# Two prompt convolutions computed in the combining stage, and value pages issued ahead of chunk stores

### What does this kernel compute?

```python
b_c, c_c, h_c, q, k, v, logf, q_m = split_proj(rmsnorm(xp, norm1_g), w_in, b_f)
u = c_c * h_c
y_conv = b_c * causal_conv(pad(u, 2 rows), conv_w, SEQ)      # 3 taps, 256 columns
y_fox  = fox_prompt(q, k, v, logf)                           # 8 heads of 64, causal
y_mem  = mem_attention(q_m, mk, mv)                          # 4 heads of 64, 256 memory rows
y = concat([normalize(y_conv), normalize(y_fox), normalize(y_mem)])
xp = xp + (y * out_norm_g) @ w_out
# the samples: fox_sample(...) sums softmax weights times the value pages of cache_v
```

### Which lines change?

The attention keeps the convolutions of tiles 0 and 1; those of tiles 2 and 3 move to the combining stage, whose loop runs them by the same code as the others. In SyncE's program the pages of a slot now stand ahead of the store of a chunk output, and that store stands two slots later (six after the chunk's end instead of four).

```diff
-CONVS = 4
+CONVS = 2
...
-    conv_load = {k: page_slot(AHEAD) + at for k, at in enumerate((-4, -2, 4, 8))}
-    conv_save = {k: page_slot(AHEAD) + at for k, at in ((1, 6), (2, 13), (3, 17))}
+    conv_load = {k: page_slot(AHEAD) + at for k, at in enumerate((-4, -2))}
+    conv_save = {k: page_slot(AHEAD) + at for k, at in ((1, 6),)}
...
-                    if k < 2:
-                        sp.wait_ge(s.added, AHEAD - 1 + k)
-                    elif k == 2:
-                        sp.wait_ge(s.conved, 1)
-                    else:
-                        sp.wait_ge(s.conv_out, 16 * (k - 2))
+                    sp.wait_ge(s.added, AHEAD - 1 + k)
...
-                    u = ended_at(n - 4)
+                    while done < PGROUPS * DB and page_slot(done) <= n:
+                        pages(done)
+                        done += 1
+                    u = ended_at(n - 6)
                     if u:
...
                         sp.dma_start(scratch.samp_fox[b:b + 1, :], a.row[0:1, b % 2, :]).then_inc(row_stored[b % 2], 16)
-                    while done < PGROUPS * DB and page_slot(done) <= n:
-                        pages(done)
-                        done += 1
...
-                        if all(ended_at(n - 4) != u for n in range(SLOTS_ALL)):
+                        if all(ended_at(n - 6) != u for n in range(SLOTS_ALL)):
...
-                for k in range(2, CONVS):
-                    conv(k)
                 for step, (m0, m1) in enumerate(((0, 2), (2, 3))):
...
                     pool.wait_ge(s.conv_step, steps + 4)
-                    pool.wait_ge(s.normed, k - 3)
+                    if k > 3:
+                        pool.wait_ge(s.normed, k - 3)
                     pool.tensor_tensor(y[k % 3][:, 0:CW], total_u[:], gate[:, k % 2, :], ALU.mult).then_inc(s.conv, 1)
```

### What did one profiled run look like?

How to read it: one execution, slowest core, us unless ns; L and a number is a source line. 1 busy time by engine, 2 the same in 40 slices (tenths; PEclk the granted TensorE clock), 3 DMA queues, 4 the chain that set the end, 5 groups by cost and what they waited for, 6 DMA issues and landing times. The chain is left out here.

```text
span 2740.6 us, 42301 instructions
## 1 busy us (share of the span) xinstructions
PE 2617.3 (96%) x14729; PEld 2370.1 (86%) x14729; DVE 1942.4 (71%) x2560; ACT 1167.7 (43%) x2020; POOL 1709.7 (62%) x971
## 2 busy tenths in 40 slices
PE   8999999889999999799979999999999999999998
PEld 7999898877777778677879998999989997888887
DVE  5366687488888888666478788878787775455664
ACT  4222321377777778533343334333433332222243
POOL 3486697499999999565556765666656660222232
PEclk9999999999999999999989999999999999999999
DMA  6588898566677677775634443544335636745564
GB/s 208 172 264 251 268 303 290 167 179 179 175 188 192 180 189 193 226 235 193 192 118 142 128 130 102 162 135 130 119 103 136 178 104 196 253 169 170 186 227 139
DMA packets 470725, 498.17 MB, mean 182 GB/s; under 512 B 171995, under 2 KB 359318, under 8 KB 469482
## 3 DMA queue, kind: packets, MB, share of 16 engines
q1 hardware_dynamic: 449730, 469.97, 57.2%
q10 hardware_dynamic: 20496, 24.45, 2.6%
q0 software_dynamic: 288, 1.05, 0.1%
HBM read 398.07 MB, written 94.16 MB: 180 GB/s over the span
## 5 line engine op out<-in xcount | busy, mean ns | idle before, releaser
L2622 PE MATMUL ps_gate_up<-h_hi,w_hi 128*128 128x344 f32 (+1 forms) x1848 | 595.0, 322 | 24.3 <-DVE h_lo L2512 13.0
L2624 PE MATMUL ps_gate_up<-h_hi,w_lo 128*128 128x344 f32 (+1 forms) x1848 | 595.0, 322 | 0.0
L2623 PE MATMUL ps_gate_up<-h_lo,w_hi 128*128 128x344 f32 (+1 forms) x1848 | 594.5, 322 | 0.0
L2622 PEld LDWEIGHTS ps_gate_up<-h_hi,w_hi 128*128 128x128 f32 x1848 | 350.8, 190 | 27.4 <-DVE h_lo L2512 15.1
L2623 PEld LDWEIGHTS ps_gate_up<-h_lo,w_hi 128*128 128x128 f32 x1848 | 351.2, 190 | 0.0
L2624 PEld LDWEIGHTS ps_gate_up<-h_hi,w_lo 128*128 128x128 f32 x1848 | 351.0, 190 | 0.0
L878 PE MATMUL ps_proj<-w_hi,h_hi 128*128 128x428 f32 (+1 forms) x800 | 288.8, 361 | 5.6 <-ACT proj_out L602 5.6
L879 PE MATMUL ps_proj<-w_lo,h_hi 128*128 128x428 f32 (+1 forms) x800 | 285.2, 357 | 0.0
L880 PE MATMUL ps_proj<-w_hi,h_lo 128*128 128x428 f32 (+1 forms) x800 | 284.6, 356 | 0.0
L2399 POOL TENSOR_TENSOR stock<-common 128x512 f32<-128x512 f32 x65 | 103.9, 1598 | 251.8 <-DVE w_lo L2497 236.8
L1604 DVE TENSOR_TENSOR p_lo<-ps_turned,p_hi 128x512 fp32r<-128x512 f32 (+1 forms) x352 | 210.4, 614 | 61.9 <-ACT p_hi L1491 59.4
(11 more groups left out here) (349 smaller groups left out, 6581.7 us busy)
## 6 DMA issues: line engine op xcount, KB each, us to landing
stock<-in_cache_k SPq DMA_DIRECT2D x192, 256.0 KB, 3.5
common<-in_cache_v SPq DMA_DIRECT2D x172, 256.0 KB, 3.0
stock<-act_combined SPq DMA_DIRECT2D x56, 704.0 KB, 4.3
common<-in_w_gate SPq DMA_DIRECT2D x33, 1024.0 KB, 5.2
common<-in_w_up SPq DMA_DIRECT2D x33, 1024.0 KB
common<-in_w_down SPq DMA_DIRECT2D x44, 512.0 KB, 6.0
page_v<-in_cache_v SPq DMA_DIRECT2D x84, 256.0 KB, 3.0
common<-in_w_in SPq DMA_DIRECT2D x44, 428.0 KB, 4.8
```

What stands on the lines that cost most here:

```text
L2622: pe.matmul(acc, a_hi, h_hi[:, m, d, 0:n], start=d == 0, stop=False)
L2623: pe.matmul(acc, a_hi, h_lo[:, m, d, 0:n], start=False, stop=False)
L2624: mm = pe.matmul(acc, a_lo, h_hi[:, m, d, 0:n], start=False, stop=d == H - 1)
```

### How fast was the old version?

| what | value |
|---|---|
| median of three runs | 2738.39 us (2738.0 to 2744.03) |
| the profiled execution, its own time | 2742.38 us |
| its span in the profile | 2740.6 us |
| busy share of the span: TensorE, VectorE, GpSimd, ScalarE | 96%, 71%, 62%, 43% |
| GpSimd busy from 700 to 800 us (attention) | 98.19 us of 100 |
| TensorE busy from 700 to 800 us | 93.75 us of 100 |
| TensorE busy from 1120 to 1140 us, its granted clock | 9.26 us of 20, 0.66 |
| TensorE busy from 1160 to 1180 us (combining stage) | 19.17 us of 20 |
| GpSimd's waits for value pages in the attention | 16.9 and 2.3 us |

### Faster or slower?

About level: a run takes 0.32% more time than it did.

The changed kernel took 2750.65 us (median of seven runs, 2748.47 to 2755.68); the kernel before, in seven runs, took 2744.03 us (2738.0 to 2751.63). The ratio is 1.0032, with a 95% interval of 1.0019 to 1.0045: slower by 5 to 12 us.

A forecast was written before the change was run, and what follows sets the result against it. The prediction took SyncE's queue, not arithmetic, to set the attention's end, and in-order TensorE to bound the combining stage. 2738.4 less 7 (attention's end) plus 9 (opening) gave about 2740 us, 2732 to 2748 at eight in ten.

The forecast's parts named there:

- the price of that opening: Combining stage's opening: tile 2's convolution delays its transposes, so about 9 us of TensorE time are lost.
- The attention's end, forecast 6 to 7.5 us sooner: End of the attention: SyncE's queue no longer stops for convolutions 2 and 3; last store near 1117.5, stage end 6 to 7.5 us earlier.
- One of the two parts of the forecast: Attention's end: VectorE's 2.27 and 2.00 us waits for held-up stores vanish, so the attention's matmuls end about 2 us sooner.
- Pages first fill about 7 us of GpSimd's gaps: Attention's main part: issuing pages first fills about 7 us of GpSimd's gaps; counted as nothing, since GpSimd doesn't set its end.
- Tile 2's transposes 32 to 34 us into the combining stage: Combining stage's opening: late loads, convolution, roots and normalisation make tile 2's transposes start at 32 to 34 us, before at 23.6.
- About 9 us lost by it: Combining stage: tile 2's later transposes cost in-order, nearly always busy TensorE about 9 us.
- Not given back; later tiles have room: Combining stage after tile 2: the about 9 us lost are not recovered, and later tiles' convolutions add no loss.
- The sum and the range: Whole kernel: 2738.4 less 7 plus 9 is about 2740 us; 2732 to 2748 at eight in ten.
- The way to end slower: Combining stage's opening: crowded DMA queues, tile 2's inputs five us later, tile 3's convolution delays residual's root; loss 17 us, time 2748.
- the likeliest case: Combining stage's opening: tile 2's inputs and convolution weights, issued 11 to 13 us after its start, land near 17 to 19.

### Why was the prediction wrong?

The main cause of the measured outcome: the convolutions of tiles 2 and 3, moved to the opening of the combining stage, make that opening 12.4 us longer (from its first transpose to the normalisation of tile 5: 69.58 us against 57.17), while the attention's end gets only 6.3 us shorter (3.94 us against 10.28 from the last chunk output to the next stage). That leaves 6.1 us; the medians differ by 6.6, the ratio of 1.0032 makes it 8.8 (0.0032 of 2744.03). With the convolutions alone moved, and SyncE's order left as it was, the kernel took 1.0026 times the time before; with the order alone changed, 1.000; with the two convolutions computed nowhere, 0.9973.

The step that failed is the price of that opening: the prediction took 9 us for it, the lateness of tile 2's transposes alone, and 12.4 were measured: 9.9 us of lateness, and 2.6 us more behind it, where TensorE ran at half clock.

- **The attention's end, forecast 6 to 7.5 us sooner.** Right in kind, and the size came out with some luck: SyncE no longer waited for the convolutions, and the end took 6.3 us less in the changed kernel (5.3 us less with the two convolutions computed nowhere). One of the two parts of the forecast was not there: VectorE's waits of 2.27 and 2.00 us at the last outputs were read as waits for late stores, and they came back unchanged (2.27 and 2.00). The attention's matmuls did not end 2 us sooner by them.
- **Pages first fill about 7 us of GpSimd's gaps, which count for nothing in the main part.** The gaps were not filled: GpSimd waited 19.2 us for value pages before, 18.6 with the order alone changed and 19.6 in the changed kernel. That nothing is gained in the main part fits: with only the order changed it took 546.20 us, against 546.35. In the changed kernel's profiled execution it was 5.8 us longer (552.12 us). That is no fixed cost of the change, for two kernels with the same attention program, one without the two convolutions and one that took their operands from memory at hand, needed 545.08 and 544.90. Whether long executions come more often with the new order, no run shows: six traces with it lie between 544.90 and 555.00 us, the two with the old one at 546.35 and 546.95.
- **Tile 2's transposes 32 to 34 us into the combining stage.** Right: they came at 33.5 us, where they stood at 23.6. The steps were as forecast: loads issued late into DMA engines that were full (a share of 1.07), GpSimd starting the convolution 18.7 us into the stage, the convolution 6.2 us, the normalisation 5.08 us beside the next one.
- **About 9 us lost by it.** This term was too small; the opening lost 12.4. The transposes' lateness was priced well (9.9 us). But TensorE stood idle for 10.27 us, and then the granted clock was 0.50, so that the transposes took 1.94 us instead of 1.03 and a matmul of 512 columns followed the last every 0.43 us instead of 0.23. From those transposes to the fifth group of products it took 6.44 us against 3.61, 2.8 us more, of which 2.6 were left at tile 5. The prediction priced the wait and not what the wait does to the clock, though the profile before had it at the stage's first matmuls (0.66 in that stretch). The Trainium skill, "TensorE: Matmul & The Clock Gate", section "What's actually happening", says that the slow state is the default and activity releases it; the trace agrees, with 0.50 granted after the idle stretch.
- **Not given back; later tiles have room.** Right: from the normalisation of tile 5 to the next stage it took 193.39 us, against 193.34 before.
- **The sum and the range.** A gain of 7 against a loss of 9 gave 2 us; 6.3 against 12.4 gives 6. The time lay above the range of 2732 to 2748, and the base had its share: the kernel before took 2738.39 us in the three runs at hand and 2744.03 in the seven beside the changed kernel, 5.6 of the 10.7 us by which the forecast of 2740 fell short.
- **The way to end slower.** It was named as inputs five us later and a residual's root held up, for a loss of 17 us. The inputs were no later than in the likeliest case (17 to 19 us forecast, 18.7 measured). The root's part showed when tile 3's convolution alone moved: GpSimd waited 6.24 us for inputs, and ScalarE 9.47 us for the root that stood behind the convolution in GpSimd's queue. With the root put first that opening was 3.9 us shorter, and the rest of the stall fell on the next tile.

What stays open: what the opening would cost with the inputs there in time. In the changed kernel's own trace the lateness is 8.7 us until the convolution is done and 3.5 us of normalisation beside the next convolution, less the 2.6 us for which the normalised tile had lain waiting for TensorE before the change, and the half clock comes on top. When the two convolutions took operands that lay ready, the opening was 5.0 us shorter than in the changed kernel and still 7.4 us longer than before, but there GpSimd's work fell beside VectorE's weight splits (4.61 us for two, 2.35 before). No run took the slower VectorE instructions, the longer queue on GpSimd and the half clock apart.

### What carries over to other kernels?

Work that is free in a stage's steady state isn't free in its opening: there its inputs queue behind the stage's own first loads, and no finished tiles lie ahead to cover it. Here TensorE was busy for 19.17 us of 20 with one convolution a tile beside it (1160 to 1180 us of the kernel before), and two more in the opening cost 12.4 us. Before moving an operation, find the first consumer in the new place, count from the stage's start when the operands can land, and look at what stands behind the operation in the same in-order queue. When the sum has a wait of TensorE of several microseconds, add the matmuls that will run at half clock after it (2.8 us here, after 10.27 us of idling).

### What did the runs show of the hardware?

An instruction of VectorE with two operands in SBUF (the on-chip memory) lasted until GpSimd's instruction beside it was done. In the changed kernel's timeline, late in the attention:

```profile
1077.87 3.63 POOL L1334 TENSOR_TENSOR page_v<-page_v,scores 128x2048 f32<-128x2048 f32 x1
...
1078.81 2.83 DVE L1589 TENSOR_TENSOR v_stacked<-stock,v_stacked 128x128 fp32r<-128x128 f32 x1
```

The subtraction of 128 columns took 0.59 us in the best case of the trace before. Here it ends at 1081.64, 0.14 us after GpSimd's instruction (1081.50), and TensorE waited 1.90 us behind it. The Trainium skill, "SBUF — State Buffer", section "SBUF: two separate sides", describes a port pair shared by the two engines as an exclusive lock: a VectorE instruction with two inputs in SBUF and a GpSimd instruction that reads SBUF shut each other out, and the second is blocked for the whole of the first. The trace agrees, with that 2.83 us.

Executions of one attention program also differ by as much as the effect studied. From the first to the last chunk output three kernels with the changed kernel's attention took 544.90, 545.08 and 552.12 us. In the longest the granted clock fell to 0.89 in three stretches of 15 us (from 905, 1045 and 1080 us) that ran at 1.00 in the execution of 545.08 us. Whether these drops made it longer or came of its waits isn't shown; the execution of 544.90 us had a smaller drop, to 0.97, in the first of the stretches. A difference of 6 us in one trace is therefore no evidence until a second execution shows it.
